# Decoder step on one core: flipping and scaling the second attention head with a diagonal matrix

### What is the reference?

```
s = q @ k.T + bias(distance)          # masked, per head and branch
p = exp(s - max(s));  p = p / sum(p)
o = gate_cmp * o_cmp + gate_sel * (p_sel @ v_sel) + gate_win * (p_win @ v_win)
```

### Which lines change?

For the second head of every step but the smallest (128 keys), Pool no longer scales the probabilities. It multiplies the identity by the coefficient column, which gives a diagonal matrix `dg` of 128x128 (three buffers), and PE flips the unscaled probabilities by a float32 product with that diagonal in place of a transpose. The first head, and both heads of the smallest step, are scaled as before, by a multiplication of two tensors with a broadcast column in place of a tensor-scalar multiplication.

```diff
+        dg = [place(f"dg{k}", (128, 128), f32, at_)[0]
+              for k, at_ in enumerate((w_at + 32768, w_at + 32768 + 512, h_at + 32768))]
...
                     for j in range(i + 1):
-                        last = nc.tensor.transpose(pm[f][:, 128 * j:128 * j + 128],
-                                                   Pb[2 * (s % 3) + f][:, 128 * j:128 * j + 128], ident[:, :])
+                        out, p = pm[f][:, 128 * j:128 * j + 128], Pb[2 * (s % 3) + f][:, 128 * j:128 * j + 128]
+                        if f == 0 or i == 0:
+                            last = nc.tensor.transpose(out, p, ident[:, :])
+                        else:
+                            last = mm(out, p, dg[s % 3][:, :], start=True, stop=True)
...
                     p = Pb[2 * (s % 3) + f]
-                    g.tensor_scalar(p[:, 0:W], p[:, 0:W], cc[n % 2][:, 2 * i + f:2 * i + f + 1], None, ALU.mult)\
-                        .then_inc(S["P_scaled"], 1)
+                    c = cc[n % 2][:, 2 * i + f:2 * i + f + 1]
+                    if f == 0 or i == 0:
+                        g.tensor_tensor(p[:, 0:W], p[:, 0:W], c.to_broadcast([128, W]), ALU.mult).then_inc(S["P_scaled"], 1)
+                    else:
+                        if s >= 3:
+                            pool.wait_ge(S["PT_done"], 2 * s - 4)
+                        g.tensor_tensor(dg[s % 3][:, :], ident[:, :], c.to_broadcast([128, 128]), ALU.mult)\
+                            .then_inc(S["P_scaled"], 1)
```

### What did one profiled run look like?

One profiled execution on the slowest core, in us unless ns is written; L12 is line 12 of the kernel. 1 busy time (PEld: TensorE's weight loads), 2 busy tenths in 40 slices (PEclk: granted clock), 3 DMA queues, 4 the chain that ended last, 5 costly groups with the idle time before them and its releaser, 6 DMA issues.

```text
span 1618.2 us, 32501 instructions
## 1 busy us (share of the span) xinstructions
PE 1511.9 (93%) x12225; PEld 1368.6 (85%) x12225; DVE 789.6 (49%) x1459; ACT 609.6 (38%) x1067; POOL 330.3 (20%) x336
## 2 busy tenths in 40 slices
PE   4899998899999999999988999997989999999996
PEld 3799996799999999889757755565949999999995
DVE  2534435666515664362132277656275663266634
ACT  3423333533323333252242266643353342233422
POOL 0011122011101112300003389951211110011120
PEclk9899999899999999999998899999989999999998
DMA  8523337333332333623963214643562333233321
GB/s 291 175 79 91 91 117 263 115 91 91 104 91 79 91 96 108 227 74 102 225 188 66 93 28 131 194 120 89 183 233 78 88 101 92 83 91 90 110 72 59
DMA packets 270472, 193.81 MB, mean 120 GB/s; under 512 B 32771, under 2 KB 236851, under 8 KB 270245
## 3 DMA queue, kind: packets, MB, share of 16 engines
q1 hardware_dynamic: 267761, 184.38, 38.1%
q10 hardware_dynamic: 2628, 8.33, 1.5%
HBM read 186.80 MB, written 10.45 MB: 122 GB/s over the span
## 4 chain that ended last, share of the span: by engine, by line
PE 77%; POOL 8%; DVE 8%; ACT 3%; SPq 2%; issue 1%; DMA 1%; DVEq 0%; ACTq 0%
PE pu L783 67%; POOL Pb L2120 8%; PE pu L719 2%; DVE x L1678 1%; PE pn L703 1%; PE pu L731 1%; PE pn L901 1%; DVE nt L1677 1%; PE pm L719 1%; DVE rstd L1645 1%; DVE nt L1658 1%; DMA xs<-in_x_prompt 1%; DVE Ss L1868 0%; DVE h_lo L1668 0%; PE pn L950 0%
## 5 line engine op out<-in xcount | busy, mean ns | idle before, releaser
L783 PE MATMUL pu<-h_hi,w_hi 128*128 128x260 f32 x2240 | 457.9, 286 | 21.0 <-DVE h_lo L1668 17.1
L783 PE MATMUL pu<-h_hi,w_lo 128*128 128x260 f32 x2240 | 454.5, 285 | 0.0
L783 PE MATMUL pu<-h_lo,w_hi 128*128 128x260 f32 x2240 | 454.4, 285 | 0.0
L783 PEld LDWEIGHTS pu<-h_hi,w_hi 128*128 128x128 f32 x2240 | 349.2, 191 | 28.1 <-issue 19.7
L783 PEld LDWEIGHTS pu<-h_hi,w_lo 128*128 128x128 f32 x2240 | 348.9, 190 | 0.0
L783 PEld LDWEIGHTS pu<-h_lo,w_hi 128*128 128x128 f32 x2240 | 348.6, 190 | 0.0
L1694 DVE TENSOR_TENSOR w_lo<-w_raw,w_hi 128x1024 fp32r<-128x1024 f32 (+1 forms) x164 | 215.7, 1316 | 245.3 <-ACT w_hi L1144 210.4
L1144 ACT ACTIVATE w_hi<-w_raw 128x1024 fp32r<-128x1024 f32 (+1 forms) x158 | 175.9, 1117 | 62.2 <-PE pu L783 62.2
L783 PE MATMUL pu<-act_hi,w_hi 128*128 128x260 f32 x832 | 167.8, 283 | 0.1
L783 PE MATMUL pu<-act_hi,w_lo 128*128 128x260 f32 x832 | 167.5, 283 | 0.0
L783 PE MATMUL pu<-act_lo,w_hi 128*128 128x260 f32 x832 | 167.3, 282 | 0.0
(11 more groups left out here) (313 smaller groups left out, 1634.4 us busy)
## 6 DMA issues: line engine op xcount, KB each, us to landing
w_raw<-in_ffn_w_up SPq DMA_DIRECT2D x88, 512.0 KB, 3.8
mw_z<-in_mod_w SPq DMA_DIRECT2D x14, 2048.0 KB, 13.0
w_raw<-in_ffn_w_down SPq DMA_DIRECT2D x32, 704.0 KB, 4.4
w_raw<-in_a_w_in SPq DMA_DIRECT2D x24, 512.0 KB, 3.7
mw_w<-in_mod_w SPq DMA_DIRECT2D x6, 2048.0 KB, 12.5
mw_h<-in_mod_w SPq DMA_DIRECT2D x4, 2048.0 KB, 11.0
w_raw<-in_w_kv SPq DMA_DIRECT2D x12, 512.0 KB, 3.6
w_raw<-in_a_w_out SPq DMA_DIRECT2D x8, 512.0 KB, 3.5
```

The costliest lines, as they stand in the source:

```text
L783: last = mm(pu[slot][:, PSO + HALF * c:PSO + HALF * (c + 1)], w[:, k, :], h[:, k, HALF * c:HALF * (c + 1)], start=(k == 0 and w is w_hi[s] ...
```

### What were the times without the change?

| | |
|---|---|
| time, median of 3 runs | 1618.87 us (1617.89 to 1622.94) |
| span of the profiled execution | 1618.2 us |
| busy PE, VectorE, ScalarE, Pool | 93%, 49%, 38%, 20% |
| attention stage | about 918 to 1076 us of the span |
| chain that ended last, by line | PE products of the dense layers 67%, Pool scaling of `Pb` 8% |
| Pool scaling of `Pb`, 128 instructions | 136.0 us busy |
| Pool subtraction `act_lo` (tensor with tensor), 520 columns | 1317 ns mean |

### What happened to the run time?

The edit cost 0.63% of the run time.

The changed kernel took 1631.09 us (1628.36 to 1632.26, 5 runs) against 1618.87 us before: a ratio of 1.0063, 95% interval 1.0049 to 1.0077. It is slower by some 8 to 12 us. The forecast was 1595 us.

The account below looks back on a forecast made before the run. Pool was taken to bound the attention stage at 9.47 us a block; with VectorE next and waits between engines, about 8.0 was expected. Saving 1.5 us x 16, 24 us, gave 1595 us, range 1583 to 1608.

Parts of the forecast that it names:

- Pool was the limit before: Attention stage: Pool sets the pace, busy 8.50 of 9.47 us a block and waiting 0.96 for the coefficient.
- at most 6.66 us of work a block: Pool in the attention stage: first head's 4.25 us plus 4 x 0.603 for diagonals and last step, 1.84 less a block.
- a dearer broadcast: Pool's multiplication by a broadcast column at 5 ns a column: block about 11.2 us, kernel some 1646 us; slower given 0.07.
- a product costs about as much: PE's flips: eight transposes took 0.92 us in weight loads, eight weighing products 0.85, so nine float32 products cost about the same.
- a doubled price of some 1 us a block: PE's flips: if two full-width loads doubled a product's cost, nine products would add some 1 us to PE.
- PE's flips would no longer wait for Pool: PE in the attention stage: flips stop waiting for Pool, set against some 1 us of possible added product cost.
- Then VectorE is next: Attention stage after Pool's saving: VectorE limits next, 108.92/16 or 6.8 us a block, ScalarE 6.2.
- about 8.0 us a block: Attention stage: in-order engines wait on each other, so a block takes about 8.0 us, not 6.8; 24 us less over 16.

### Why was the prediction wrong?

A block below is the four steps of one pair of heads and branch, 512 to 128 keys; the stage has 16. The flip is PE's turning over of the probabilities, by a transpose or by the product with the diagonal, and the weighing is PE's product of the flipped probabilities with the values.

**The main cause.** The nine float32 products of a block put 0.8 to 1.0 us on PE, and PE's in-order sequence was already the next limit, 0.16 us a block behind Pool. With the transposes put back and all of Pool's new work kept (the second head's coefficient is then missing from the result), the kernel took 1615.1 us and a block 9.30 us; with the products and Pool's old work it took 1632.14 us and 10.21 us. The change as a whole stands at 10.12 us a steady block against 9.46 before. The stage grew by 9.0 us, of the measured 8 to 12 for the kernel.

**Right: Pool was the limit before, and it is not after.** The prediction gave Pool at most 6.66 us of work a block. It was 4.4, because the multiplication with a broadcast column is cheaper than the old one (1039 against 1564 ns for 512 columns). The named way to a slower kernel, a dearer broadcast, went the other way.

**The step that failed first: "a product costs about as much" as a transpose.** It was read from eight products of the weighing, sixteen records, whose weight loads took 0.85 us, beside eight transposes in 0.92. But the weighing's products run in pairs, one head on each half of the array's columns: when those of the second head were left out beyond the first tile of keys, the phase of ten records still took the 1.02 us of sixteen. A full-width product has no partner. It leaves two records where a transpose leaves one, and costs 0.114 us more (1.03 us over nine products, between two kernels in which PE does not wait for ScalarE's copy of the flipped tiles). Written in the rounded type, as one record, the same product brought the block to 9.26 us and the kernel to 1618.25 us. The prediction did name a doubled price of some 1 us a block, which is what came, and then set it aside because PE's flips would no longer wait for Pool. Little of such a wait was there to win back: in the whole stage before, the view marks PE's flips as idle 1.6 us for Pool and 10.0 us for ScalarE's copy.

```profile
L988 PE MATMUL pm<-ident,Pb 128*128 128x128 f32 x320 | 51.7, 290 | 12.2 <-ACT PTb L1462 10.0 <-POOL Pb L2120 1.6
```

**The step that failed second: "Then VectorE is next", with about 8.0 us a block.** It divided busy times by the 16 blocks: 6.8 us for VectorE, 6.2 for ScalarE. The row that it used gives PE 144.16 us of the 158, the highest of all, and the prediction passed over it; the text ahead of it says that PE's ends are modelled. With transposes and Pool out of the way, the starts of PE's phases stand 9.30 us apart from block to block. So Pool could give back no more than 0.16 us a steady block; with Pool's cheaper form alone, without any diagonal, the stage became 4.1 us shorter, 1.8 of it in the first two blocks, and the kernel took 1615.05 us against 1620.28 beside it. This step weighs more than the first: with transposes in place of the products the kernel, at 1615.1 us, would still have missed the forecast of 1595 by 20 us, and the products add the other 16.

**What those 9.30 us hold.** Part of them is a wait. ScalarE copied the first head's flipped tiles only after both exponentials of its step, and PE waited for that copy at the small steps. Moved ahead of the second exponential, with Pool's cheaper form and transposes, a block took 8.60 us and the kernel 1607.63 us, a ratio of 0.9929 (0.9908 to 0.995) to the kernel before. In the kernel before, the same move gave nothing (1621.11 against 1620.63 us beside it), since Pool still held the block at 9.46 us. The guess of 8.0 us for the engines behind PE was not far off: with the weighing cut to one tile of keys a block took 8.31 us on average. But they were not next in line.

**What stays open.** The first weight load of PE's scores and of its weighing starts 0.17 us after the last one of the phase ahead, without a marked wait. Taking the wait away ahead of the scores did not change it (1608.43 us, 8.60 us a block); a weighing without one was not tried. The Trainium skill, page "TensorEngine Tiling (Array Packing)", section "Key Properties", says that changing the tiling mode drains TensorE; the three phases use 64 rows, 64 columns and the whole array, but no run here tried the phases in one mode. At 8.60 us a block, with Pool and the copy out of the way, PE still counted, since less weighing brought 8.31; what holds the 8.31 is not shown.

### What carries over to other kernels?

Work that moves off the limiting engine lands on another one, and the gain ends at the second limit: read that limit from the starts of the other engine's phases over one round of the loop, less what it waits there for the first limit, not from its busy time over the stage. Take the price of an operation from rows of the same shape and the same place in the array; sixteen narrow records that run in pairs say nothing of eight wide products. And before work is moved, try the cheaper form of it where it stands: here the other form of the Pool multiplication, with one copy moved ahead, brought 0.7% where the move to PE cost 0.6%.

### What did the hardware show that was not expected?

Pool multiplies by a broadcast column with two tensors faster than with a scalar column: (1039 - 399) / 384 = 1.67 ns a column against (1564 - 603) / 384 = 2.50.

VectorE's tiny product for the coefficient, of two columns, grew when Pool ran the cheaper form for both heads. The groups by line and shape of that kernel, 918 to 1078 us:

```profile
L1890 DVE TENSOR_TENSOR cc<-cc,gat 128x2 f32<-128x2 f32 x64 | 23.0, 360 | 2.2
...
L1889 DVE RECIPROCAL cc<-den 128x2 f32<-128x2 f32 x64 | 10.2, 160 | 0.0
```

Before, the same product took 188 ns on average and the reciprocal 160 ns; only the one with two inputs grew. The Trainium skill, page "GPSIMD Engine Reference", section "1. Specifications", says that Pool shares its SBUF interfaces with VectorE and contends with its instructions that have two inputs in SBUF; the two rows agree.

The mean hides two cases. Three products of that kernel and the Pool work around them:

```profile
978.51 5.03 POOL L2121 TENSOR_TENSOR Pb<-Pb,cc 128x512 f32<-128x512 f32 x6 [1.65 <-DVE cc L1890]
...
980.20 0.37 DVE L1890 TENSOR_TENSOR cc<-cc,gat 128x2 f32<-128x2 f32 x1
...
981.52 0.75 DVE L1890 TENSOR_TENSOR cc<-cc,gat 128x2 f32<-128x2 f32 x1
...
985.17 0.16 DVE L1890 TENSOR_TENSOR cc<-cc,gat 128x2 f32<-128x2 f32 x1
```

The 31 products that began while Pool was idle took 160 to 163 ns. The 33 that began during a Pool multiplication took 365 to 974, and each ended 15 to 19 ns after that Pool instruction did: VectorE waited for the end of it. With Pool's old form, in the kernel before, 16 that began 0.48 us or more before the end of a multiplication still took 160 to 163 ns, and the longest of all took 571. The moment at which the two meet counts too: in the changed kernel, with the cheaper form but less of it, the mean was 168 ns.
